# Expert weights past stationary activations, as fp32r high and low parts formed on three engines

## The chip, the cores and the metric

The kernel runs on one core of a Trainium2 chip. The metric is the device time of one execution in microseconds, as the median of several runs.

## The reference

One layer of a hybrid streaming encoder for 1024 prompt frames and 64 frames of a running stream. A recurrent branch and an attention branch are merged and added to x, and then comes the part that the change is about, a mixture of experts. Each of the 1088 rows goes to two of 32 experts. All of it is in float32. Of the mixture the reference says:

```python
def expert_block(args):
    xblk, e = args
    hdn = jax.nn.silu(xblk @ w_gate_e[e]) * (xblk @ w_up_e[e])
    return hdn @ w_down_e[e]
```

The gate and up weights of an expert are 1024 x 512 and the down weights 512 x 1024, so each expert has three matrices of 2 MB.

## The kernel before

The program has stages, each a block of its own with one instruction stream for each engine: `normalize`, `forget_gates`, `attend`, `project`, `recurrent`, `project`, then in `back` the stages `merge`, `route`, `experts` and `combine`. A stage ends when all of its engines have ended.

`route` sorts the rows into slots: a block of 96 slots (`CAP`) holds rows of one expert. There are as many blocks as the register `passes` says, two to a pass; here 16 passes, 32 blocks. `expert_of` names the expert of each block. GpSimd scatters the rows to `slot_x` in device memory, and `combine` later gathers the results from `slot_y`.

`experts` works through the blocks. Everything is fp32. TensorE turns the 96 x 1024 block of x with eight transposes (`turn_x`, L1693), and VectorE copies them out of PSUM (`take_x`, L1748). With the weights as the stationary operand and the 96 columns of xT streaming, 32 products form gate and 32 form up (L1711), both transposed: 128 hidden features by 96 rows, four times. ScalarE takes Silu of gate (L1735), VectorE multiplies with up into hT (L1759). For the down product hT is stationary and the down weights stream, eight products of 512 columns (L1722). ScalarE copies y out of PSUM and sends it to `slot_y` (L1738, L1740).

The order of the work is written by hand, in loops over passes with two blocks in each, by semaphores. Weights and x have two buffers each. SyncE's stream (L1673 to L1682) loads for block b+2: x once x of b+1 is turned, gate and up once the up products of b are done, down once y of b is done. The weights of expert 0 are loaded in `merge` (L1352), those of expert 1 in `route` (L1479).

The helper `product` (L96 to L103) is used in the earlier stages. It multiplies operands that are split into an fp32r high part and an fp32r low part, with three products: high by high, high by low, low by high. There ScalarE rounds the high parts and VectorE or GpSimd forms the low part as the difference.

`alone` increments a semaphore that nobody waits for; it keeps two waits from standing in one instruction.

## Time and profile before

| | us |
|---|---|
| median of 3 runs | 2829.99 |
| lowest, highest | 2828.66, 2830.87 |
| span of the profiled execution, first to last instruction | 2837.0 |
| TensorE busy | 2443.5 (86%) |
| VectorE busy | 887.6 (31%) |
| ScalarE busy | 640.3 (23%) |
| GpSimd busy | 167.9 (6%) |
| granted clock, mean | 0.917 |

The span of the profiled execution is 7.0 us above the median of the runs. Durations of single instructions come from this one execution. A clock of 1.00 is the full rate of TensorE (2.4 GHz) and 0.50 the lower of its two levels (1.2 GHz). Matmuls are pipelined and their ends are modelled, so the distance between two starts tells the rate of a row of them. In the groups the first number after the bar is busy time in us and the second the mean of one in ns; an fp32 matmul leaves two records.

### The profile page before, as it was taken

Reading aid. Unit: us, or ns where it says so; the run is one execution under the profiler, and the core shown is the slowest. Engines: PE = TensorE matmul, PEld = TensorE weight load, DVE = VectorE, ACT = ScalarE, POOL = GpSimd, SP = SyncE. Lnnn points to the kernel's source line nnn. Section 1 sums busy time; section 2 is a strip of 40 time slices with the busy share of each in tenths; the row PEclk is TensorE's granted clock in tenths of the full one; section 3 lists DMA queues with packets and bytes.
Section 4 is the critical chain, followed back from the end, with each engine's and each line's share of the span. In section 5 each row is a group of like instructions: output and inputs, shape, how many; then the busy total and the mean of one; then the engine's idle time right before and its main releaser. Section 6 shows DMA issues by size and latency. Waiting matters only on the chain. (4 is left out here: it accounts for less than half of the span.)

```text
span 2837.0 us, 38540 instructions
## 1 busy us (share of the span) xinstructions
PE 2443.5 (86%) x14272; PEld 2013.2 (71%) x14272; DVE 887.6 (31%) x1415; ACT 640.3 (23%) x1073; POOL 167.9 (6%) x175
## 2 busy tenths in 40 slices
PE   4678979888898998799899579989369999999993
PEld 2666867667686766799788479945258887788772
DVE  5345354544535453211456432111400000000003
ACT  3133222332222321211466321111001100100010
POOL 0111010110101000000111100000100000000002
PEclk9788999999899965899999889999679999999996
DMA  2211120202111010311455431160468888888875
GB/s 89 58 39 32 46 76 1 76 1 76 31 45 54 0 54 8 108 44 30 140 184 161 137 102 44 30 221 0 152 212 326 328 312 317 326 327 325 306 294 200
DMA packets 237268, 376.83 MB, mean 133 GB/s; under 512 B 17840, under 2 KB 125656, under 8 KB 237176
## 3 DMA queue, kind: packets, MB, share of 16 engines
q1 hardware_dynamic: 216008, 302.26, 31.3%
q0 software_dynamic: 17600, 61.18, 6.7%
q10 hardware_dynamic: 3584, 12.58, 1.1%
q14 instruction: 54, 0.44, 0.1%
q8 instruction: 22, 0.36, 0.1%
HBM read 301.60 MB, written 74.39 MB: 133 GB/s over the span
## 5 line engine op out<-in xcount | busy, mean ns | idle before, releaser
L1711 PEld LDWEIGHTS e_gate_ps<-e_xT,e_gate 128*128 128x128 f32 x2048 | 236.3, 194 | 17.1 <-issue 17.1
L1711 PE MATMUL e_gate_ps<-e_xT,e_gate 128*128 128x96 f32 x2048 | 235.7, 276 | 1.1 <-DVE e_xT L1748 1.1
L1711 PE MATMUL e_up_ps<-e_xT,e_up 128*128 128x96 f32 x2048 | 233.9, 275 | 0.0
L1711 PEld LDWEIGHTS e_up_ps<-e_xT,e_up 128*128 128x128 f32 x2048 | 231.3, 192 | 0.0
L1722 PE MATMUL e_y_ps<-e_down,e_hT 128*96 128x512 f32 x512 | 227.4, 597 | 0.0
L1759 DVE TENSOR_TENSOR e_hT<-e_act,e_up_ps 128x384 f32<-128x384 f32 x32 | 17.7, 553 | 649.7 <-PE e_up_ps L1711 649.7
L1248 DVE COPY probsT<-turn_ps 128x512 f32<-128x512 f32 (+4 forms) x232 | 131.5, 567 | 251.5 <-PE turn_ps L1018 228.1
L1038 PEld LDWEIGHTS out_ps<-v_new,probsT 128*128 128x128 f32 x1152 | 162.7, 213 | 61.0 <-DVEq L84 44.2
L101 PE MATMUL proj_ps<-w_qkv_hi,xh 128*128 128x384 f32 x544 | 195.4, 359 | 9.2 <-PEq L285 9.2
L1038 PE MATMUL out_ps<-v_new,probsT 128*128 128x64 f32 x1152 | 183.3, 301 | 20.1 <-DVEq L84 19.0
L1148 ACT ACTIVATE probs_s<-scores,neg_max 128x256 f32<-128x256 f32 (+7 forms) x128 | 95.1, 743 | 447.5 <-DVEq L84 447.1
L103 PE MATMUL proj_ps<-w_qkv_hi,xl 128*128 128x384 f32 x544 | 185.8, 342 | 0.0
L102 PE MATMUL proj_ps<-w_qkv_lo,xh 128*128 128x384 f32 x544 | 185.7, 341 | 0.0
L1722 PEld LDWEIGHTS e_y_ps<-e_down,e_hT 128*96 128x96 f32 x512 | 80.8, 163 | 124.6 <-issue 119.2
L994 PE MATMUL scores<-qkT 65*128 65x512 f32 (+3 forms) x384 | 161.5, 534 | 5.7 <-DVEq L84 4.9
L1018 PE MATMUL turn_ps<-ident,probs_s 128*128 128x128 f32 (+1 forms) x712 | 128.7, 297 | 34.3 <-ACTq L84 26.4
L1234 DVE TENSOR_REDUCE neg_max<-scores 128x1 f32<-128x256 f32 (+7 forms) x128 | 97.0, 758 | 151.5 <-PE scores L996 121.2
L1738 ACT COPY e_y<-e_y_ps 96x1024 f32<-96x1024 f32 x32 | 32.3, 1008 | 462.4 <-PE e_y_ps L1722 462.4
L1387 PE MATMUL m_prod<-m_w_o,mT 128*128 128x512 f32 (+1 forms) x288 | 126.6, 598 | 10.9 <-DMA m_w_o<-w_o 10.9
L1018 PEld LDWEIGHTS turn_ps<-ident,probs_s 128*128 128x128 f32 (+1 forms) x712 | 91.2, 153 | 53.8 <-ACTq L84 38.8
L101 PEld LDWEIGHTS proj_ps<-w_qkv_hi,xh 128*128 128x128 f32 x544 | 105.4, 194 | 10.6 <-issue 9.7
L1387 PEld LDWEIGHTS m_prod<-m_w_o,mT 128*128 128x128 f32 (+1 forms) x288 | 53.0, 187 | 78.9 <-issue 67.7
(344 smaller groups left out, 4113.7 us busy)
## 6 DMA issues: line engine op xcount, KB each, us to landing
e_gate<-w_gate_e SPq DMA_DIRECT2D x32, 2048.0 KB, 9.2
e_up<-w_up_e SPq DMA_DIRECT2D x32, 2048.0 KB, 15.0
e_down<-w_down_e SPq DMA_DIRECT2D x32, 2048.0 KB, 13.5
slot_x<-zrows POOLq DMA_DIRECT2D x48, 440.0 KB, 6.3
e_x<-slot_x SPq DMA_DIRECT2D x33, 384.0 KB, 13.0
w_qkv<-w_in SPq DMA_DIRECT2D x24, 512.0 KB, 9.9
slot_y<-e_y ACTq DMA_DIRECT2D x32, 384.0 KB, 6.2
slot_y<-zrows POOLq DMA_DIRECT2D x24, 352.0 KB, 9.5
```

The source lines that it names most:

```text
L101: nc.tensor.matmul(out, a_hi, b_hi, start=start, stop=False)
L102: nc.tensor.matmul(out, a_hi, b_lo, start=False, stop=False)
L103: return nc.tensor.matmul(out, a_lo, b_hi, start=False, stop=stop)
L994: te.matmul(half(n)[:, c0:c0 + w], qkT[:, h, t * P:(t + 1) * P], qkT[:, 2 + h, c0:c0 + w], start=True, stop=not diagonal)
L1018: last = te.transpose(turn_ps[0:w, bank, s * P:(s + 1) * P], src[:, j * P:j * P + w], g.ident[:, :])
L1038: last = te.matmul(out_ps[:, 0:HD], pt, v_new[:, j, h * HD:(h + 1) * HD], **flags)
L1148: chain(sc.activation(probs[n % 2][:, 0:w], half(n)[:, 0:w], ACT.Exp, bias=neg_max[:, n:n + 1], accum_out=total[:, n:n + 1]), exp_ready)
L1234: chain(v.tensor_reduce(neg_max[:, n:n + 1], half(n)[:, 0:(UNITS[n][1] + 1) * P], X_AXIS, ALU.max, negate=True), max_ready)
L1248: chain(v.tensor_copy(probsT[q % 2][0:rows, 0:len(js) * P], turn_ps[0:rows, m % 2, 0:len(js) * P]), turn_taken[m % 2])
L1387: last = te.matmul(prod[0:rows(t), t % 2, c * BANK:(c + 1) * BANK], g.mT[:, k, t * P:t * P + rows(t)], w_o[:, k, c * BANK:(c + 1) * BANK], ...
L1711: last = te.matmul(out[:, f * CAP:(f + 1) * CAP], weights[u][:, k, f * P:(f + 1) * P], xT[:, k, :], start=(k == 0), stop=(k == KT - 1))
L1722: last = te.matmul(y_ps[:, c * BANK:(c + 1) * BANK], hT[:, f * CAP:(f + 1) * CAP], w.down[u][:, f, c * BANK:(c + 1) * BANK], start=(f == 0 ...
```

## The change

The expert stage is written anew. Each matrix is cut into two pieces of 128 x 2048 values, six per expert: 0 and 1 are gate, 2 and 3 up, 4 and 5 down. Each has one raw buffer (`e_raw0` to `e_raw5`) instead of two. ScalarE rounds a piece to its high part (`high`), and its low part is the difference, formed on VectorE for pieces 0, 1, 3 and 4 and on GpSimd for pieces 2 and 5 (`low`). High and low parts go into a ring of three slots: pieces 0 and 3 use slot 0, pieces 1 and 4 slot 1, pieces 2 and 5 slot 2. Now xT and hT are stationary, also in two parts, and the weights stream 512 columns at a time, twelve fp32r products per piece, 72 per block. Gate and up come out with rows on partitions, so h is turned by four transposes (`turn_h`). x and y have one buffer each.

All loops run over single blocks. In a step TensorE, ScalarE and VectorE take pieces 0 to 3 of block b and then 4 and 5 of block b-1. The weights of the first block are loaded in `merge`; `route` loads none. 31 semaphores of the first two stages are cleared on SyncE in `attend`, to be used again. Unchanged rows between the marks are left out; of the old expert stage, which is printed above, the removed lines are not repeated.

```diff
-        sem = g.sem
+        sem = g.early_sem
...
                 load_qkv(sp, g, 1)
                 load_past_k(0)
+                for done in g.early:
+                    sp.sem_clear(done)
...
-                w.load_in(sp, g, 0, 0)
-                w.load_down(sp, g, 0, 0)
+                for c in range(PIECES):
+                    w.load(sp, g, c, 0)
...
-                w.load_in(sp, g, 1, 1)
-                w.load_down(sp, g, 1, 1)
...
+PIECES, PIECE, RING = 6, 2048, 3
...
+        self.raw = [ctx.enter_context(nc.sbuf_tensor(f"e_raw{c}", [P, PIECE], F32)) for c in range(PIECES)]
+        self.loaded = [g.sem(f"e_loaded{c}") for c in range(PIECES)]
+
+    def load(self, sp, g, c, e):
+
+        half = slice(c % 2 * 2, c % 2 * 2 + 2)
+        if c < 4:
+            w = (g.w_gate_e, g.w_up_e)[c // 2]
+            src = w[0, bass.ds(e, 1)].rearrange("o (a p b) n -> p (o a) (b n)", p=P, b=2)[:, half, :]
+        else:
+            src = g.w_down_e[0, bass.ds(e, 1)].rearrange("o (a p) n -> p (o a) n", p=P)[:, half, :]
+        sp.dma_start(self.raw[c][:, :].rearrange("p (a n) -> p a n", a=2), src).then_inc(self.loaded[c], 16)
...
+        xb = sb("x", [CAP, D])
+        x_hi, x_lo = sb("xT_hi", [P, KT, CAP], F32R), sb("xT_lo", [P, KT, CAP], F32R)
+        act_sb, h_sb = sb("act", [CAP, F_EXP]), sb("h", [CAP, F_EXP])
+        h_hi, h_lo = sb("hT_hi", [P, FT, CAP], F32R), sb("hT_lo", [P, FT, CAP], F32R)
+        y_sb = sb("y", [CAP, D])
+        w_hi, w_lo = ([sb(f"w_{part}{u}", [P, PIECE], F32R) for u in range(RING)] for part in ("hi", "lo"))
...
+                with sp.Fori(0, n * 2 - 1) as i:
+                    e = sp.value_load(expert_of[0:1, bass.ds(i + 1, 1)], min_val=0, max_val=EXPERTS - 1)
+                    sp.wait_ge(x_turned, i + 1)
+                    alone(sp, g)
+                    load_x(i + 1)
+                    for c in range(PIECES):
+                        later = c if c < 4 else c + PIECES
+                        sp.wait_ge(wh_ready, i * PIECES + later + 1)
+                        alone(sp, g)
+                        sp.wait_ge(wl_ready[c % RING], i * 2 + later // RING + 1)
+                        alone(sp, g)
+                        w.load(sp, g, c, e)
...
+                def piece(c, u, at, uses):
+                    pe.wait_ge(wh_ready, at + 1)
+                    alone(pe, g)
+                    pe.wait_ge(wl_ready[u], uses + 1)
+                    alone(pe, g)
+                    for r in range(4):
+                        cols = slice(r * BANK, (r + 1) * BANK)
+                        if c < 4:
+                            k, last_k = c % 2 * 4 + r, KT - 1
+                            out, parts = (gate_ps, up_ps)[c // 2][:, :], (x_hi[:, k, :], x_lo[:, k, :])
+                        else:
+                            k, last_k = c % 2 * 2 + r // 2, FT - 1
+                            out, parts = y_ps[:, r % 2 * BANK:(r % 2 + 1) * BANK], (h_hi[:, k, :], h_lo[:, k, :])
+                        last = product(nc, out, parts, (w_hi[u][:, cols], w_lo[u][:, cols]), k == 0, k == last_k)
+                    last.then_inc(w_used, 1)
+
+                def inner(b, later):
+                    pe.wait_ge(xh_ready, b + 1)
+                    pe.wait_ge(xl_ready, b + 1)
+                    alone(pe, g)
+                    if later:
+                        pe.wait_ge(act_ready, b)
+                        alone(pe, g)
+                    piece(0, 0, b * PIECES, b * 2)
+                    if later:
+                        turn_h(b - 1)
+                    piece(1, 1, b * PIECES + 1, b * 2)
+                    piece(2, 2, b * PIECES + 2, b * 2)
+                    piece(3, 0, b * PIECES + 3, b * 2 + 1)
+
+                def outer(b, u, at, uses):
+                    pe.wait_ge(hh_ready, b + 1)
+                    pe.wait_ge(hl_ready, b + 1)
+                    alone(pe, g)
+                    pe.wait_ge(y_kept, b + 1)
+                    alone(pe, g)
+                    piece(4, u, at, uses)
+                    piece(5, u + 1, at + 1, uses)
...
+                with pe.Fori(0, n * 2 - 1) as i:
+                    inner(i + 1, True)
+                    turn_x(i + 2)
+                    outer(i, 1, i * PIECES + PIECES + 4, i * 2 + 3)
+                turn_h(n * 2 - 1)
+                outer(n * 2 - 1, 0, n * (2 * PIECES), n * 4)
...
+                def high(c, u, b, at, ringed=True):
+                    act.wait_ge(w.loaded[c], b * 16 + 16)
+                    if ringed:
+                        act.wait_ge(w_used, at + 1)
+                    alone(act, g)
+                    sc.copy(w_hi[u][:, :], w.raw[c][:, :]).then_inc(wh_ready, 1)
...
+                def step(b, later):
+                    at = b * PIECES
+                    high(0, 0, b, at)
+                    high(1, 1, b, at + 1)
+                    high(2, 2, b, at + 2)
+                    if later:
+                        keep_y(b - 2, at)
+                    high_h(b - 1)
+                    high(3, 0, b, at + 3)
+                    silu(b)
+                    if later:
+                        store_y(b - 2)
+                    high(4, 1, b - 1, at + 4)
+                    high(5, 2, b - 1, at + 5)
+                    high_x(b + 1)
...
+                    nc.gpsimd.tensor_tensor(w_lo[2][:, :], w.raw[c][:, :], w_hi[2][:, :], ALU.subtract).then_inc(wl_ready[2], 1)
...
+                with pool.Fori(0, n * 2 - 1) as i:
+                    low(2, i * PIECES + PIECES + 2)
+                    low(5, i * PIECES + PIECES + 5)
...
+                with dve.Fori(0, n * 2 - 1) as i:
+                    at = i * PIECES + PIECES
+                    low(0, 0, at)
+                    low(1, 1, at + 1)
+                    low_h(i)
+                    low(3, 0, at + 3)
+                    low(4, 1, at + 4)
+                    hidden(i + 1)
+                    low_x(i + 2)
```

The functions `low` on VectorE and GpSimd wait for the piece's high part and the ring slot; `high_x`, `low_x`, `high_h` and `low_h` split x and h out of PSUM in the same way; `keep_y` copies y and `store_y` sends it.

The first place is SyncE's queue in the expert loop. `e_x_turned` counts turned blocks of x, `e_up_ready` and `e_y_ready` finished products. Before, for the second block of a pass:

```order
L1676 TENSOR_LOAD expert_of
L1676 ISA x2
L1669 ISA [waits e_x_turned]
L1669 DMA e_x1<-slot_x 96x1024
L1632 ISA [waits e_up_ready]
L1632 DMA e_gate1<-w_gate_e 128x8x512
L1633 DMA e_up1<-w_up_e 128x8x512
L1636 DMA e_down1<-w_down_e 128x4x1024 [waits e_y_ready]
```

And now, for the loads into the first raw buffer and the last two (`e_wh_ready` counts rounded pieces, `e_wl_ready` low parts of a ring slot):

```order
L1669 TENSOR_LOAD expert_of
L1669 ISA x2
L1664 ISA [waits e_x_turned]
L1664 DMA e_x<-slot_x 96x1024
L1675 ISA
L1677 ISA [waits e_wh_ready]
L1630 ISA [waits e_wl_ready0]
L1630 DMA e_raw0<-w_gate_e 128x2x1024
...
L1677 REGISTER_ALU [waits e_wh_ready]
L1630 DMA e_raw4<-w_down_e 128x2x1024 [waits e_wl_ready1]
L1675 REGISTER_ALU
L1630 DMA e_raw5<-w_down_e 128x2x1024 [waits e_wh_ready,e_wl_ready2]
```

A load now waits for two conversions of the old piece instead of for TensorE's products, and the loads of buffers 4 and 5 wait for pieces that are converted at the end of the following step.

The second place is ScalarE in the same loop. Before, for one block:

```order
L1735 ACTIVATE e_act<-e_gate_ps 128x384 [waits e_gate_ready]
L1737 ISA [waits e_y_ready]
L1738 COPY e_y0<-e_y_ps 96x1024 [waits e_y_stored0]
L1739 REGISTER_ALU
L1740 ISA [waits e_y_kept]
L1740 DMA slot_y<-e_y0 96x1024
```

And now, from the third piece of the step to its end (`e_loaded` tells that a piece has landed, `e_w_used` counts pieces that TensorE has multiplied):

```order
L1766 CAST e_w_hi2<-e_raw2 128x2048 [waits e_w_used]
L1782 ISA [waits e_w_used]
L1784 COPY e_y<-e_y_ps 96x1024 [waits e_y_stored]
L1774 CAST e_hT_hi<-e_hT_ps 128x384 [waits e_h_turned]
L1764 REGISTER_ALU [waits e_loaded3]
L1766 CAST e_w_hi0<-e_raw3 128x2048 [waits e_w_used]
L1777 REGISTER_ALU
L1778 ACTIVATE e_act<-e_gate_ps 96x512 [waits e_w_used]
L1789 ISA [waits e_y_kept]
L1789 DMA slot_y<-e_y 96x1024
```

The roundings of the weights stand in one queue with Silu, the copy of y and the high parts of h and x.

The third place is TensorE between the up products and the down products. Before:

```order
L1711 MATMUL e_up_ps<-e_xT,e_up0 128x96 [waits e_up_loaded0]
L1711 MATMUL e_up_ps<-e_xT,e_up0 128x96 x31
L1693 MATMUL e_xT_ps<-ident,e_x1 128x96 [waits e_x_loaded1]
L1693 MATMUL e_xT_ps<-ident,e_x1 128x96 x7
L1722 MATMUL e_y_ps<-e_down0,e_hT 96x512 [waits e_y_kept,e_down_loaded0,e_h_ready]
L1722 MATMUL e_y_ps<-e_down0,e_hT 96x512 x7
```

And now (`e_hh_ready` and `e_hl_ready` are the two parts of h):

```order
L1693 MATMUL e_xT_ps<-ident,e_x 128x96 [waits e_x_loaded]
L1693 MATMUL e_xT_ps<-ident,e_x 128x96 x7
L1704 ISA [waits e_hh_ready,e_hl_ready,e_y_kept]
L1706 ISA [waits e_wh_ready]
L101 MATMUL e_y_ps<-e_w_hi1,e_hT_hi 96x512 [waits e_wl_ready1]
L102 MATMUL e_y_ps<-e_w_lo1,e_hT_hi 96x512
L103 MATMUL e_y_ps<-e_w_hi1,e_hT_lo 96x512
L101 MATMUL e_y_ps<-e_w_hi1,e_hT_hi 96x512
```

The turn of the next x stands ahead of the down products as before, and its x comes from the single buffer.

## Rows read from the trace of the kernel before

**Rows 1.** Page, costliest groups, expert stage: busy us, mean ns, idle us before.

```profile
L1711 PE MATMUL e_gate_ps<-e_xT,e_gate 128*128 128x96 f32 x2048 | 235.7, 276 | 1.1 <-DVE e_xT L1748 1.1
L1711 PE MATMUL e_up_ps<-e_xT,e_up 128*128 128x96 f32 x2048 | 233.9, 275 | 0.0
L1722 PE MATMUL e_y_ps<-e_down,e_hT 128*96 128x512 f32 x512 | 227.4, 597 | 0.0
```

**Rows 2.** Windows: length; busy of PE, PEld, DVE, ACT, POOL; clock, DMA share, GB/s.

```profile
2100.00:2760.00 660.00, 660.00 (x4560) 528.29 (x4559) 45.30 (x60) 64.20 (x75) 0.00 (x0) 1.00 0.87 321
```

**Rows 3.** Timeline, expert stage: start, duration, engine, line, names.

```profile
2098.04 7.11 PE L1722 MATMUL e_y_ps<-e_down,e_hT 128*96 128x512 f32 x16
...
2405.80 0.38 SPq L1632 DMA_DIRECT2D e_gate<-w_gate_e  x1
...
2413.50 1.01 ACT L1738 COPY e_y<-e_y_ps 96x1024 f32<-96x1024 f32 x1 [14.49 <-PE e_y_ps L1722]
...
2414.68 0.36 ACTq L1740 DMA_DIRECT2D slot_y<-e_y  x1
...
2427.68 0.55 DVE L1759 TENSOR_TENSOR e_hT<-e_act,e_up_ps 128x384 f32<-128x384 f32 x1 [20.40 <-PE e_up_ps L1711]
2428.29 7.11 PE L1722 MATMUL e_y_ps<-e_down,e_hT 128*96 128x512 f32 x16
...
2780.56 7.11 PE L1722 MATMUL e_y_ps<-e_down,e_hT 128*96 128x512 f32 x16
```

**Rows 4.** Timeline, TensorE: fp32r products at half and at full clock.

```profile
102.12 0.52 PE L102 MATMUL proj_ps<-w_qkv_lo,xh 128*128 128x384 f32 x1
102.44 0.52 PE L103 MATMUL proj_ps<-w_qkv_hi,xl 128*128 128x384 f32 x1
...
300.08 0.33 PE L103 MATMUL proj_ps<-w_qkv_hi,xl 128*128 128x384 f32 x1
300.25 0.33 PE L101 MATMUL proj_ps<-w_qkv_hi,xh 128*128 128x384 f32 x1
```

**Rows 5.** Grouped lines, ScalarE: rounding to fp32r.

```profile
L1115 ACT CAST w_qkv_hi<-w_qkv 128x3072 fp32r<-128x3072 f32 x7 | 19.2, 2737 | 0.0
L694 ACT CAST pr_wp_hi<-pr_w 128x1024 fp32r<-128x1024 f32 x8 | 8.4, 1051 | 73.3 <-PE pr_proj_ps L103 71.1 <-DMA pr_w<-w_rnn_out 2.2
```

**Rows 6.** Grouped lines, VectorE: low parts, two inputs in SBUF.

```profile
L726 DVE TENSOR_TENSOR pr_wp_lo<-pr_w,pr_wp_hi 128x1024 fp32r<-128x1024 f32 x8 | 9.8, 1226 | 3.0 <-ACT pr_wp_hi L694 1.9 <-DVE mT L739 1.1
L751 DVE TENSOR_TENSOR pr_b_lo<-pr_b,pr_b_hi 128x1092 fp32r<-128x1092 f32 x4 | 5.2, 1296 | 7.7 <-ACT pr_b_hi L711 7.7
```

**Rows 7.** Grouped lines, GpSimd: low parts of 3072 columns.

```profile
L910 POOL TENSOR_TENSOR w_qkv_lo<-w_qkv,w_qkv_hi 128x3072 fp32r<-128x3072 f32 x7 | 46.7, 6664 | 596.8 <-ACT w_qkv_hi L1115 596.8
```

**Rows 8.** Windows, two microseconds each, of a burst of weight loads.

```profile
2407.00:2409.00 2.00, 2.00 (x6) 0.72 (x5) 0.29 (x1) 0.00 (x0) 0.00 (x0) 1.00 0.69 195
2415.00:2417.00 2.00, 2.00 (x21) 2.00 (x19) 0.00 (x0) 0.00 (x0) 0.00 (x0) 1.00 1.05 387
2421.00:2423.00 2.00, 2.00 (x20) 2.00 (x20) 0.00 (x0) 0.03 (x1) 0.00 (x0) 1.00 1.04 424
```

**Rows 9.** Timeline, the first turn of x, with the clock at 0.50.

```profile
2077.54 1.54 PE L1693 MATMUL e_xT_ps<-ident,e_x 96*128 96x96 f32 x8 [48.73 <-DMA e_x<-slot_x]
```

**Rows 10.** Windows around two returns of TensorE from idle time.

```profile
1854.00:1856.00 2.00, 1.98 (x3) 0.95 (x4) 0.00 (x0) 0.00 (x0) 0.00 (x0) 0.50 1.05 387
1856.00:1858.00 2.00, 2.00 (x5) 0.94 (x4) 0.00 (x0) 0.00 (x0) 0.00 (x0) 0.72 1.04 385
2084.00:2086.00 2.00, 2.00 (x12) 2.00 (x12) 0.00 (x0) 0.00 (x0) 0.00 (x0) 0.55 0.00 0
```

**Rows 11.** Tile of the down weights, SyncE's register moves, min/median/max ns.

```profile
L1636 SPq MOVE e_down<-w_down_e x30: 29/29/29, 2098.6 to 2737.1; - x30
```

**Rows 12.** Timeline, VectorE and GpSimd at the same time.

```profile
505.55 6.67 POOL L910 TENSOR_TENSOR w_qkv_lo<-w_qkv,w_qkv_hi 128x3072 fp32r<-128x3072 f32 x1 [91.33 <-ACT w_qkv_hi L1115]
...
507.14 5.90 DVE L1213 TENSOR_TENSOR qk_sb<-qk_sb,qk_rstd 128x768 f32<-128x768 f32 x1 [0.23 <-DVE probsT L1248]
```

More of the change, by code:

```diff
@@ L1695, in turn_x, with turn_h @@
                     last.then_inc(x_turned, 1)
+                def turn_h(b):
+                    pe.wait_ge(h_ready, b + 1)
+                    alone(pe, g)
+                    for f in range(FT):
+                        last = te.transpose(hT_ps[:, f * CAP:(f + 1) * CAP], h_sb[:, f * P:(f + 1) * P], g.ident[0:CAP, 0:CAP])
+                    last.then_inc(h_turned, 1)
+                def piece(c, u, at, uses):
[13 more added lines that the diff above has]
+                    last.then_inc(w_used, 1)
@@ new lines, in high_h, with silu, keep_y @@
+                def high_h(b):
+                    act.wait_ge(h_turned, b + 1)
+                    sc.copy(h_view(h_hi), hT_ps[:, 0:FT * CAP]).then_inc(hh_ready, 1)
+                def silu(b):
+                    act.wait_ge(w_used, b * PIECES + RING + 2)
+                    sc.activation(act_sb[:, :], gate_ps[:, :], ACT.Silu).then_inc(act_ready, 1)
+                def keep_y(b, used):
+                    act.wait_ge(w_used, used + RING)
+                    act.wait_ge(y_stored, b * 16 + 32)
+                    alone(act, g)
+                    sc.copy(y_sb[:, :], y_ps[:, :]).then_inc(y_kept, 1)
@@ new lines, in _ @@
+                n = act.value_load(passes[0:1, 0:1], **limits)
+                act.sem_inc(y_stored, 32)
+                high_x(0)
+                for c in range(3):
+                    high(c, c, 0, c, ringed=False)
+                high(3, 0, 0, 3)
+                silu(0)
+                high_x(1)
+                act.wait_ge(wh_ready, 4)
+                act.sem_inc(wh_ready, 2)
+                step(1, False)
+                with act.Fori(0, n * 2 - 2) as i:
+                    step(i + 2, True)
@@ new lines, in _, with low @@
+                high(4, 0, n * 2 - 1, n * (2 * PIECES))
+                high(5, 1, n * 2 - 1, n * (2 * PIECES) + 1)
+                keep_y(n * 2 - 2, n * (2 * PIECES))
+                high_h(n * 2 - 1)
+                store_y(n * 2 - 2)
+                keep_y(n * 2 - 1, n * (2 * PIECES) + 2)
+                store_y(n * 2 - 1)
+                act.wait_ge(y_stored, n * 32 + 32)
+                alone(act, g)
+            @block.gpsimd
+            def _(pool):
+                def low(c, at, ringed=True):
+                    pool.wait_ge(wh_ready, at + 1)
+                    alone(pool, g)
+                    if ringed:
+                        pool.wait_ge(w_used, at + 1)
+                    alone(pool, g)
+                    nc.gpsimd.tensor_tensor(w_lo[2][:, :], w.raw[c][:, :], w_hi[2][:, :], ALU.subtract).then_inc(wl_ready[2], 1)
+                n = pool.value_load(passes[0:1, 0:1], **limits)
+                low(2, 2, ringed=False)
+                pool.wait_ge(wl_ready[2], 1)
+                pool.sem_inc(wl_ready[2], 1)
+                with pool.Fori(0, n * 2 - 1) as i:
+                    low(2, i * PIECES + PIECES + 2)
+                    low(5, i * PIECES + PIECES + 5)
@@ new lines, in _ @@
+                low_x(0)
+                for c in range(2):
+                    low(c, c, c, ringed=False)
+                low(3, 0, 3)
+                hidden(0)
+                low_x(1)
+                dve.wait_ge(wl_ready[1], 1)
+                dve.sem_inc(wl_ready[1], 1)
+                with dve.Fori(0, n * 2 - 1) as i:
[7 more added lines that the diff above has]
+                    low_x(i + 2)
@@ L1764, in combine @@
+                low(4, 0, n * (2 * PIECES))
+                low(5, 1, n * (2 * PIECES) + 1)
+                low_h(n * 2 - 1)
 def combine(nc, g, x1, gates, slots):
@@ L1815, in back @@
                 mixed.close()
-                w.second(nc, g.right)
                 route(nc, g, w, xn2, logits, gates, slots, passes, expert_of)
@@ L1847, in layer, with early_sem @@
     g.sem = lambda name: ctx.enter_context(nc.semaphore(name))
+    g.early, early = [], ExitStack()
+    def early_sem(name):
+        g.early.append(early.enter_context(nc.semaphore(name)))
+        return g.early[-1]
+    g.early_sem = early_sem
     g.slots_cleared = g.sem("slots_cleared")
@@ L1873, in layer @@
             forget_gates(nc, g)
+            early.close()
             attend(nc, g)
```

154 lines of the change are left out of this document (53 added, 101 removed).

## The prediction

> **What bounds the kernel now.** I read the grouped lines first. In the expert stage TensorE runs three groups without a gap: gate, up and down products, 697 us of busy time between them, with 1.1 us of idle time in front [rows 1]. The windows say the same: from 2100 to 2760 us TensorE is busy for all 660 us at granted clock 1.00, while the DMA engines are busy for 0.87 of it and move 321 GB/s [rows 2]. The timeline gives the pace: the first down product starts at 2098.04 and the last at 2780.56, 31 blocks later, so one block takes 22.02 us [rows 3]. So TensorE is the bound, and VectorE, ScalarE and GpSimd have next to nothing to do here. A change that shortens TensorE's part can gain only until another engine, the transfers, or a chain through all of them takes more than 22.02 us.
>
> **What the change takes off TensorE.** An fp32 product of 512 columns makes two records, and 16 of them take 7.11 us, 0.44 us each [rows 3]. The fp32r products elsewhere in this program start every 0.17 us for 384 columns at clock 1.00 and every 0.32 us at 0.50 [rows 4]: one column per cycle (160 and 320 ns), and 10 to 13 ns on top at the full clock. For 512 columns that is 213 + 13 = 226 ns. A piece is 12 products, 2.71 us (5.12 us at half clock); six pieces are 16.3 us. With 8 turns of x and 4 of h (0.1 us each; eight take 1.54 us at half clock, [rows 9]) TensorE has 17.5 us of work per block instead of 22.02. Taken alone that would be worth 4.5 us a block, 140 us in all. The Silu table load in the old loop goes too, but it sat in ScalarE's idle time and is worth nothing.
>
> **What it adds.** Per block, in the new stage:
> ScalarE rounds six pieces. 128x1024 takes 1.05 us and 128x3072 2.74 us, so 128x2048 is 1.89 us by interpolation [rows 5]; the copy of y takes 1.01 us for 1024 columns [rows 3], from which I estimate h, x and Silu at 1.9 us together, so ScalarE has some 14.3 us. VectorE forms four low parts. 1024 columns take 1.226 us and 1092 take 1.296, 1.04 ns a column, so 2048 take 2.29 us [rows 6]. GpSimd forms two. 3072 columns take 6.66 us, so two thirds are 4.44 us [rows 7]. The transfers are 6.29 MB of weights, 0.39 of x and 0.39 of y. With the queue full the engines move 387 to 424 GB/s [rows 8]; at 400 a piece of 1.05 MB takes 2.6 us, x 1.0 us, and all of it 17.7 us. No single sum exceeds 22.02. What counts is whether they overlap.
>
> **They do not, because of the load queue.** SyncE issues loads in program order, and each load waits until both halves of the old piece in its buffer are formed. In the loop the pieces of a step come in the order 0, 1, 2, 3 of block b and then 4, 5 of block b-1, while SyncE's order is 0 to 3 and then 4 and 5. The wait in front of load 4 is for the piece at the end of the next step. So loads 0 to 3 for the next block, whose buffers have long been free, stand behind loads 4 and 5 until the very last low part of the step (piece 5, on GpSimd) is done. Then the queue is empty and everything is asked for at once. I price the loop that this closes, from x landing to the next x landing:
> 1. TensorE turns x: 1.54 us, as in the row at half clock [rows 9].
> 2. It multiplies pieces 4 and 5: 2 x 2.71 = 5.42 us.
> 3. TensorE has idled some 10 us before this, so the clock is down. After such a gap it read 0.50 when work came back at 1854 and rose about 3 us later; where turns of x came first, at 2077.5, it rose only at about 2085.8 [rows 9, 10]. I take the nearer case, 3 us of dense work at half clock, 1.5 us lost.
> 4. ScalarE rounds piece 2, whose ring slot piece 5 has just freed: 1.89 us.
> 5. GpSimd forms its low part: 4.44 us.
> 6. TensorE multiplies piece 2, which frees the slot for piece 5: 2.71 us.
> 7. ScalarE rounds piece 5: 1.89 us. GpSimd forms its low part: 4.44 us.
> 8. SyncE issues load 5, then x. A load begins to move 2.2 us after its issue: one issued at 2405.80 into an empty queue gives half of the full rate for the window from 2407 to 2409, so it began at about 2408.0 [rows 3, 8]. Load 5 takes 2.6 us and x 1.0 us behind it, 0.2 us to signal: 6.0 us.
> 9. Nine hand-overs between engines at 0.15 us, 1.35 us. The rows have 0.06 us (product of h at 2427.68 + 0.55 to TensorE at 2428.29) and 0.17 us (copy of y at 2413.50 + 1.01 to its store at 2414.68) [rows 3].
> The sum is 31.2 us per block. A second loop goes through the weights: load 5, x and loads 0, 1, 2 land 13.8 us after load 5's issue, then steps 4 to 7 (15.4 us) and six hand-overs (0.9 us), 30.1 us. A third stays on TensorE: x turned (1.5), five pieces 4, 5, 0, 1, 2 (13.6), h turned (0.4), clock (1.5), then step 7 (6.3), step 8 (6.0) and hand-overs (0.9), 30.2 us. Three loops within about 1 us of each other: mending one of them alone brings little.
>
> So the forecast is 31.2 - 22.02 = 9.2 us more per block, times 31, 285 us, and about 5 us at the two ends (the first block waits for x and its low part, 1.8 us, and the last is no longer covered at all). That makes 290 us. The profiled span is 2837.0 us, 7 us above the median of the runs; I carry the difference over and take 2830 + 290 = **3120 us**.
>
> **Edits at nothing.** The 31 semaphore clears on SyncE come early, beside the first pair's work; the nearest row, a register move on that queue, takes 29 ns, 0.9 us in all if that cover fails [rows 11]. The loads of expert 1 no longer stand in routing: they ended before the first scatter, so nothing was waiting for them. What this costs later is inside the loop above. In the merge stage the same bytes go out in six loads instead of three.
>
> **Bounds of the unknown terms.** Hand-overs between 0.05 and 0.25 us: 0.9 us either way. Clock: nothing lost (2.2 us less with the turn of x) up to slow for the 8.3 us of the second case (2.7 us more). Rate: 387 to 424 GB/s, 0.3 us either way on step 8. Since the second loop stays when the first shrinks, the low end is 28.5 us per block. The high end, with two of the three against me, is 34.5 us. With the ends: 3030 to 3225 us.
>
> **The lock between VectorE and GpSimd.** VectorE's low parts have two inputs in SBUF, and so have GpSimd's. In the rows a VectorE product of that kind of 768 columns, 0.8 us by 1.04 ns a column, took 5.90 us when it began 1.6 us into GpSimd's subtraction. It ended 0.8 us after that one, which kept its 6.67 us [rows 7, 12]. So the later one waits in full. I count no loss in the sum, because on the chain piece 2 meets VectorE only at the end of piece 1, and low part 3, which waits behind it, is not on the chain. The Trainium skill, SBUF — State Buffer, section "Who interferes with whom", says that the instruction which starts first holds the shared pair and the other blocks fully, whichever engine it is. By that rule GpSimd could wait too, which no row here shows.
>
> **Rivals.**
> - *GpSimd waits as well.* If low part 1 is running when piece 2 comes, step 5 grows by up to 2.29 us: 33.5 us per block, 71 us more, 3190 us. For it: VectorE's low parts 0 and 1 stand right in front, as loads land one piece at a time. Against: piece 2 also waits for piece 5's slot. 15%, inside the range.
> - *The clock stays at its lower level*, or a 512-column fp32r product takes 0.44 us as a 512-column fp32 record does. The third loop then has five pieces at 5.12 us, 25.6 instead of 13.6 + 1.5: 40.7 us per block, 3415 us. For it: a gap of 10 us comes back in each block. Against: in both rows the clock rises after dense work, and here some 11 us of it follow the gap. The Trainium skill, TensorE: Matmul & The Clock Gate, section "HAM oscillation — how this bites in real kernels", describes a kernel that starts every burst cold after a wait for DMA. The rows agree that it starts slow, and that it recovers. 6%.
> - *A shorter loop*: the cycle exists, but rounding and transfers hide better than I see, 26.4 to 28.5 us, around 3000 us. The floor is ScalarE's own 13.4 us up to the end of piece 5 (all but x), 4.4 for its low part and 8.6 until load 0 has landed, 26.4 us. 3%.
> - *Faster.* The load queue keeps ahead: loads 0 to 3 are under way while pieces 4 and 5 are formed. Then the longest sum decides: the shared port, 4 x 2.29 + 2 x 4.44 = 18.0 us, some 19.5 with hand-overs. Below 22.02 the stage gains: 31 x 2.5 less 5 is 73 us, 2757 us. It decides once the queue is no longer empty at a step's end. Against it stands the order of the waits in SyncE's rows. 4%.
> - *Nothing changes*, by two effects that cancel, 1%.
>
> **How the numbers follow.** The forecast has 71%, the rival with the lock 15%, so a range of 3030 to 3225 us holds a little over 80%. A difference of 0.2% (5.7 us) is about what a measurement of this kernel can tell. Slower by more: 71 + 15 + 6 + 3 = 95%. Within: 1%. Faster: 4%.
>
> **What would show it.** In the new profile the pitch of piece 5's products should be 28.5 to 34.5 us. TensorE should be busy for about 60% of the stage, with one gap of some 10 us per block that ends with x landing. All of loads 4, 5, x, 0, 1, 2, 3 should be issued within 7 us or so, and the DMA share should fall from 0.87 to about 0.6. Low parts should read 4.4 us on GpSimd and 2.3 on VectorE, with the third longer. The sum is wrong if loads 0 to 3 are issued before GpSimd ends piece 5, if a rounding is far from 1.9 us, or if the clock reads 0.50 through the dense parts.

## The result, and the profile after

| | before | after |
|---|---|---|
| median, us | 2829.32 (4 runs) | 3158.74 (4 runs, 3157.85 to 3165.23) |
| span of the profiled execution | 2837.0 | 3157.3 |
| TensorE busy | 2443.5 (86%) | 2374.0 (75%) |
| VectorE busy | 887.6 (31%) | 1235.6 (39%) |
| ScalarE busy | 640.3 (23%) | 1025.8 (32%) |
| GpSimd busy | 167.9 (6%) | 455.1 (14%) |
| granted clock, mean | 0.917 | 0.870 |

The changed kernel takes 1.117 times as long (95% interval 1.1155 to 1.1184). That is 329 us more, where the forecast had 290. The time, 3158.7 us, lies inside the range of 3030 to 3225 us.

The window over the expert stage answers [rows 2]; its columns are those of that group.

```profile
2100.00:2760.00 660.00, 412.20 (x1707) 284.30 (x1705) 253.80 (x143) 287.15 (x204) 186.49 (x41) 0.82 0.59 216
```

TensorE is busy for 412 of 660 us, 62%, where it was busy for all of them. The DMA share fell from 0.87 to 0.59 and the clock from 1.00 to 0.82. No engine is busy all the time and the transfers are not either, so what bounds the stage must be a chain of waits.

The waits that end on TensorE between 2100 and 3100 us, and the first of all the waits (engine, line, what it waited for: us in total, times, longest us):

```profile
POOL e_w_lo L1838 <- ACT e_w_hi L1766: 708.2, 61, 19.0
...
PE e_xT_ps L1693 <- DMA e_x<-slot_x: 340.2, 31, 11.8
...
PE e_up_ps L101 <- POOL e_w_lo L1838: 34.8, 30, 1.2
```

TensorE has two waits per block, 11 us for x and 1.16 us for GpSimd. GpSimd itself waits for 708 us, so it is no bound either, though the last of these lines could be read that way. One turn of the loop shows who holds whom. This is the timeline of the profile after, from one landing of x to the next (start, duration, engine, line, names, idle time before it and what ended it); rows that are not on the chain are left out.

```profile
2604.05 1.52 PE L1693 MATMUL e_xT_ps<-ident,e_x 96*128 96x96 f32 x8 [11.07 <-DMA e_x<-slot_x]
...
2605.28 0.72 PE L101 MATMUL e_y_ps<-e_w_hi,e_hT_hi 128*96 128x512 f32 x1
...
2612.95 0.39 PE L101 MATMUL e_gate_ps<-e_w_hi,e_xT_hi 128*96 128x512 f32 x1
...
2613.24 1.91 ACT L1766 CAST e_w_hi<-e_raw 128x2048 fp32r<-128x2048 f32 x1 [0.86 <-PE e_y_ps L103]
...
2615.42 4.60 POOL L1838 TENSOR_TENSOR e_w_lo<-e_raw,e_w_hi 128x2048 fp32r<-128x2048 f32 x1 [18.42 <-ACT e_w_hi L1766]
...
2618.73 5.64 DVE L1857 TENSOR_TENSOR e_w_lo<-e_raw,e_w_hi 128x2048 fp32r<-128x2048 f32 x2 [1.39 <-ACT e_w_hi L1766]
...
2620.17 0.45 PE L101 MATMUL e_up_ps<-e_w_hi,e_xT_hi 128*96 128x512 f32 x1 [1.16 <-POOL e_w_lo L1838]
...
2623.27 1.91 ACT L1766 CAST e_w_hi<-e_raw 128x2048 fp32r<-128x2048 f32 x1 [1.54 <-PE e_up_ps L103]
...
2624.52 5.96 SPq L1630 DMA_DIRECT2D e_raw<-w_down_e  x2
...
2625.45 4.50 POOL L1838 TENSOR_TENSOR e_w_lo<-e_raw,e_w_hi 128x2048 fp32r<-128x2048 f32 x1 [5.43 <-ACT e_w_hi L1766]
...
2631.73 0.34 SPq L1664 DMA_DIRECT2D e_x<-slot_x  x1
...
2632.56 1.15 SPq L1630 DMA_DIRECT2D e_raw<-w_gate_e  x2
...
2634.03 1.13 SPq L1630 DMA_DIRECT2D e_raw<-w_up_e  x2
...
2636.82 1.53 PE L1693 MATMUL e_xT_ps<-ident,e_x 96*128 96x96 f32 x8 [10.88 <-DMA e_x<-slot_x]
```

Read it from the bottom. TensorE idles until x lands at 2636.8. x is issued at 2631.73, behind load 5. The two loads of w_down_e are one row that starts at 2624.52 and ends at 2630.48: load 4 is issued at its start, load 5 at its end, once GpSimd has finished at 2629.95. GpSimd waited for the rounding at 2623.27, this for the products of piece 2 from 2620.17, and they for GpSimd's low part at 2615.42. What released each row stands in a row above it. Loads 5, x and 0 to 3 leave between 2630.1 and 2635.2. Load 4 leaves 5.6 us ahead of load 5. It leaves when VectorE has ended the low part of piece 4 (2618.73 + 5.64 = 2624.37). Until then SyncE stands at load 4, and everything behind it in the queue stands too. This turn takes 32.8 us where a block took 22.02 [rows 3].

The costliest groups of the page (busy us, mean ns, idle us before and what ended it) answer [rows 5 to 7]:

```profile
L1766 ACT CAST e_w_hi<-e_raw 128x2048 fp32r<-128x2048 f32 x192 | 366.3, 1910 | 136.1 <-PE e_y_ps L103 73.3
L1838 POOL TENSOR_TENSOR e_w_lo<-e_raw,e_w_hi 128x2048 fp32r<-128x2048 f32 x63 | 287.8, 4569 | 741.3 <-ACT e_w_hi L1766 741.3
L1857 DVE TENSOR_TENSOR e_w_lo<-e_raw,e_w_hi 128x2048 fp32r<-128x2048 f32 x129 | 327.3, 2556 | 126.4 <-ACT e_w_hi L1766 126.4
```

**Where the 329 us are.** The Silu of a block starts first at 2080.38 and last at 3072.93. The first interval is 20.3 us and the 30 after it 32.41 us on average, 992.6 us in all; before, 31 intervals took 682.5. That is 310 us. From the last Silu to the end are 84.4 us, before 64.2: 20 us more. From the first turn of x to the first Silu are 15.5 us, before 12.8: 3 us more. The sum is 333 us, and the two profiled spans differ by 320.3. The 13 us between them lie ahead of the stage: the first turn of x starts at 2077.5 us before and at 2064.9 after. About 11 of these had gathered by 2016 us, most of them in the attention stage, whose work is the same in both. They differ from one execution to the next: in e8 below, which runs the changed code up to its expert loop, the first turn is only 5.3 us earlier than before, at 2072.2. And the profiled execution of the kernel before was a long one, 7.7 us above the median of its runs, where the one after is 1.4 us below its own.

### The profile page after: what moved, and what is told of

Read it like the earlier page. It is cut to its first block and busy times, and to the rows that moved or that the text cites. A ratio compares the mean times of both kernels' runs of the same rounds, so it can differ in the third digit from the quotient of the medians.

```text
span 3157.3 us, 37568 instructions
## 1 busy us (share of the span) xinstructions
PE 2374.0 (75%) x12096; PEld 1888.2 (60%) x12096; DVE 1235.6 (39%) x1576; ACT 1025.8 (32%) x1315; POOL 455.1 (14%) x238
## 5 line engine op out<-in xcount | busy, mean ns | idle before, releaser
L1766 ACT CAST e_w_hi<-e_raw 128x2048 fp32r<-128x2048 f32 x192 | 366.3, 1910 | 136.1 <-PE e_y_ps L103 73.3
L1838 POOL TENSOR_TENSOR e_w_lo<-e_raw,e_w_hi 128x2048 fp32r<-128x2048 f32 x63 | 287.8, 4569 | 741.3 <-ACT e_w_hi L1766 741.3
L1857 DVE TENSOR_TENSOR e_w_lo<-e_raw,e_w_hi 128x2048 fp32r<-128x2048 f32 x129 | 327.3, 2556 | 126.4 <-ACT e_w_hi L1766 126.4
L1693 PE MATMUL e_xT_ps<-ident,e_x 96*128 96x96 f32 x264 | 49.9, 368 | 387.3 <-DMA e_x<-slot_x 387.3
L1693 PEld LDWEIGHTS e_xT_ps<-ident,e_x 96*128 96x128 f32 x264 | 41.5, 222 | 401.7 <-issue 401.6
L1861 DVE TENSOR_TENSOR e_xT_lo<-e_xT_ps,e_xT_hi 128x768 fp32r<-128x768 f32 x33 | 31.6, 957 | 421.8 <-ACT e_xT_hi L1770 421.8
L1040 PE MATMUL out_ps<-v_new,probsT 128*128 128x64 f32 x1152 | 179.4, 297 | 21.3 <-DVEq L84 20.1
L1770 ACT CAST e_xT_hi<-e_xT_ps 128x768 fp32r<-128x768 f32 x33 | 26.5, 802 | 472.1 <-PE e_xT_ps L1693 472.1
L912 POOL TENSOR_TENSOR w_qkv_lo<-w_qkv,w_qkv_hi 128x3072 fp32r<-128x3072 f32 x7 | 46.7, 6674 | 591.6 <-ACT w_qkv_hi L1117 591.6
L101 PE MATMUL e_up_ps<-e_w_hi,e_xT_hi 128*96 128x512 f32 x256 | 102.4, 400 | 34.8 <-POOL e_w_lo L1838 34.8
L101 PE MATMUL e_y_ps<-e_w_hi,e_hT_hi 128*96 128x512 f32 x256 | 126.3, 493 | 2.6 <-DVE e_hT_lo L1865 2.6
```

The costliest lines, as they stand in the source:

```text
L101: nc.tensor.matmul(out, a_hi, b_hi, start=start, stop=False)
L1040: last = te.matmul(out_ps[:, 0:HD], pt, v_new[:, j, h * HD:(h + 1) * HD], **flags)
L1766: sc.copy(w_hi[u][:, :], w.raw[c][:, :]).then_inc(wh_ready, 1)
L1838: nc.gpsimd.tensor_tensor(w_lo[2][:, :], w.raw[c][:, :], w_hi[2][:, :], ALU.subtract).then_inc(wl_ready[2], 1)
L1857: v.tensor_tensor(w_lo[u][:, :], w.raw[c][:, :], w_hi[u][:, :], ALU.subtract).then_inc(wl_ready[u], 1)
```

## The experiments

The variants were measured in three groups, e1 to e4, e5 to e7, and e8 with e9, each beside its own runs of the kernel before, whose medians were 2827.84, 2827.83 and 2831.14 us. Ratios are to these, that of the changed kernel to 2829.32. The changed kernel itself ran in none of the groups; its 3158.74 us stand for it, and the medians of before say that groups agree within 4 us. The pitch is the mean distance of two Silus, over 20 blocks from the sixth on, in the profiled execution.

| kernel | median, us | ratio, 95% interval | pitch | clock, 2200 to 2700 us |
|---|---|---|---|---|
| after | 3158.74 | 1.1155 to 1.1184 | 32.4 | 0.81 |
| e1, load order | 2791.12 | 0.9857 to 0.9894 | 20.1 | 1.00 |
| e2, six on VectorE | 3069.13 | 1.0835 to 1.0878 | 29.5 | 0.83 |
| e3, e1 and e2 | 2759.62 | 0.9745 to 0.9778 | 18.7 | 0.98 (1.00 up to 2600 us) |
| e4, x early | 3104.10 | 1.0957 to 1.1002 | 30.9 | 0.83 |
| e5, busy gap | 3132.86 | 1.1058 to 1.1095 | 31.7 | 0.97 |
| e6, half low 2 and 5 | 3067.23 | 1.0827 to 1.0863 | 29.6 | 0.80 |
| e7, half loads | 3125.28 | 1.1025 to 1.1101 | 31.2 | 0.83 |
| e8, half low 5 | 3112.86 | 1.0974 to 1.1011 | 30.8 | 0.84 |
| e9, half low 2 | 3109.77 | 1.0964 to 1.1001 | 30.9 | 0.83 |

**e1: the order of the loads.** All else is as in the change. Loads 4 and 5 of block i stand behind x and loads 0 to 3 of block i+1, the order in which the pieces are converted.

```diff
-                with sp.Fori(0, n * 2 - 1) as i:
+                with sp.Fori(0, n * 2 - 2) as i:
...
-                    for c in range(PIECES):
-                        later = c if c < 4 else c + PIECES
...
+                    for c in range(4):
+                        load_w(c, e, i * PIECES + PIECES + c + 1, i * 2 + 2 + c // RING + 1)
+                    for c in (4, 5):
+                        load_w(c, e_down, i * PIECES + PIECES + c + 1, i * 2 + 4)
```

> Only SyncE's queue differs from the changed kernel: loads 4 and 5 of a block stand behind loads 0 to 3 of the next block, in the order in which the raw buffers come free. Theory A (the load queue closes the loop): loads are under way during the whole step, the pitch falls from 32.7 us to 20 to 21 us, bound by a mix of GpSimd's and VectorE's low parts and ScalarE, and the time to 2740 to 2800 us. Theory B (the low parts on GpSimd and the roundings bound the step, whatever the loads do): pitch above 29 us, time above 3050 us.

It took 2791.1 us, 368 us less than the change and 37 (1.3%) less than the kernel before. TensorE, ScalarE, VectorE and GpSimd do the same as in the change; SyncE issues the same loads in another order and reads one more expert number per turn. So the queue order is what made the change slow, and with the queue in order the new arithmetic is worth a small gain. The new order also brings x forward; that part alone is e4, and it is worth 55 of the 368 us. In the window from 2200 to 2700 us the DMA share is 0.96:

```profile
2200.00:2700.00 500.00, 457.49 (x2095) 317.78 (x2096) 313.51 (x175) 349.66 (x249) 227.88 (x51) 1.00 0.96 350
```

What bounds e1 then is not the transfers yet: between 2100 and 2700 us none of its waits ends with a landing, and e3 below moves more bytes per us. Its timeline on ring slot 2 reads:

```profile
2504.76 1.92 ACT L1781 CAST e_w_hi<-e_raw 128x2048 fp32r<-128x2048 f32 x1 [1.56 <-PE e_up_ps L103]
2506.95 4.61 POOL L1853 TENSOR_TENSOR e_w_lo<-e_raw,e_w_hi 128x2048 fp32r<-128x2048 f32 x1 [5.46 <-ACT e_w_hi L1781]
...
2511.70 0.44 PE L101 MATMUL e_y_ps<-e_w_hi,e_hT_hi 128*96 128x512 f32 x1 [0.58 <-POOL e_w_lo L1853]
2514.80 1.91 ACT L1781 CAST e_w_hi<-e_raw 128x2048 fp32r<-128x2048 f32 x1 [1.65 <-PE e_y_ps L103]
2516.99 4.59 POOL L1853 TENSOR_TENSOR e_w_lo<-e_raw,e_w_hi 128x2048 fp32r<-128x2048 f32 x1 [5.43 <-ACT e_w_hi L1781]
...
2521.72 0.45 PE L101 MATMUL e_up_ps<-e_w_hi,e_xT_hi 128*96 128x512 f32 x1 [1.15 <-POOL e_w_lo L1853]
2524.83 1.91 ACT L1781 CAST e_w_hi<-e_raw 128x2048 fp32r<-128x2048 f32 x1 [1.53 <-PE e_up_ps L103]
```

Rounding, low part on GpSimd, products, and again for the other piece of the slot: from 2504.76 to 2524.83, 20.07 us, and the pitch is 20.1. Each row was released by the row before it.

**e2: all six low parts on VectorE**, with the change's load order.

```diff
-                with pool.Fori(0, n * 2 - 1) as i:
-                    low(2, i * PIECES + PIECES + 2)
-                    low(5, i * PIECES + PIECES + 5)
...
                     low(1, 1, at + 1)
+                    low(2, 2, at + 2)
                     low_h(i)
```

> VectorE forms all six low parts, GpSimd none; the load queue is as in the changed kernel. Theory A: the loop through the load queue stays, two low parts on it take 2.3 us instead of 4.6, and VectorE's queue gives a part of that back: pitch about 30 us, time about 3075 us. Theory B (GpSimd is the cause): the loss against the kernel before goes away, time below 2900 us.

It took 3069.1 us, 90 less than the change. Two low parts of 2.29 us stand in the loop in place of 4.60 and 4.50, 4.5 us less; the pitch fell by 2.9. The other 1.6 us come back in two places, as in e6 below. The products of piece 2 start 1.23 us after its low part ends (0.15 in the change), as TensorE is not free sooner, and from the end of low part 5 to the turn of x it is 7.63 us (6.96).

**e3: both edits.**

> Both edits: loads in the order in which buffers come free, and all six low parts on VectorE. Theory A: pitch 18.4 to 20 us, near the 17.7 us that the transfers need, time 2700 to 2760 us, 30 to 50 us below the first edit alone. If the lock between VectorE and GpSimd costs nothing once the loads keep ahead, the two are equal.

It took 2759.6 us, 32 us less than e1 and 2.4% less than the kernel before. It beats both kernels of this case, and e2's 90 us shrank to 32 as e1's order leaves less to gain. The profiled execution took 2746.3 us, 13 below the median, so the pitch of 18.7 us is that of a short one. Its waits between 2200 and 2700 us that end on ScalarE's rounding, for the gate weights (the same wait for the up and the down weights is 15.7 and 14.3 us):

```profile
ACT e_w_hi L1781 <- DMA e_raw<-w_gate_e: 35.2, 48, 1.1
```

The last Silu of e3 starts at 2659 us, so the windows of the two are compared up to 2600 us, e1 first:

```profile
2200.00:2600.00 400.00, 366.13 (x1677) 254.41 (x1678) 250.62 (x140) 279.86 (x199) 182.31 (x41) 1.00 0.97 352
...
2200.00:2600.00 400.00, 386.95 (x1795) 273.24 (x1794) 334.63 (x192) 301.36 (x215) 0.00 (x0) 1.00 1.03 377
```

At 377 GB/s and with ScalarE waiting for landings the transfers bound e3. That GpSimd's slot loop bounded e1, at 352 GB/s, fits this: without GpSimd the pitch went from 20.1 to 18.7 and a wait for transfers took its place. The first six intervals after the first take 17.9 us each, and from 2100 to 2160 us TensorE is busy for all 60 us: that is near the 17.5 us of work that the forecast gave it.

**e4: x early.** The load of the next x stands ahead of loads 4 and 5; nothing else moves.

```diff
                     for c in range(PIECES):
+                        if c == 4:
+                            sp.wait_ge(x_turned, i + 2)
+                            alone(sp, g)
+                            load_x(i + 2)
```

> Only the load of x moves: it is issued ahead of loads 4 and 5 instead of behind them, so x lands while GpSimd forms piece 5. Of the three loops of the prediction this takes away the first and the third and leaves the second, through load 0. Theory A with three nearly equal loops: pitch 0.5 to 1.5 us shorter, time 3110 to 3145 us. If the loop through x were the only long one, it would give the 4 us and more between issue and landing, below 3040 us.

It took 3104.1 us, 55 less than the change and 6 below the range expected. The wait of TensorE for x is gone, and another has come:

```profile
ACT e_w_hi L1767 <- DMA e_raw<-w_gate_e: 186.4, 32, 11.9
```

This is the forecast's second loop, load 5 and then loads 0, 1 and 2. Its pitch is 30.9 where the forecast had 30.1, and that still held 1.0 us for x, which e4 takes out of it too. So this loop was priced some 1.8 us short: from the issue of load 5 to the rounding of piece 2 are 13.4 us on average where loads without x were given 12.8, and the steps from there to the next load 5 take 17.4 where they were given 16.3. Taking x out of the first loop gives 1.5 us per block, because the second stands right behind it.

**e5: the gap filled.** Forty fp32 products of 128 columns, whose result nobody reads, stand in front of the turn of x.

```diff
                     inner(i + 1, True)
+                    for _ in range(40):
+                        te.matmul(idle_ps[:, 0:P], g.ident[:, :], g.ones[:, :], start=True, stop=True)
                     turn_x(i + 2)
```

> The changed kernel, with 40 fp32 products of 128 columns of two constants between the up products and the turn of x, into a PSUM bank that nobody reads. They fill about 8.7 us of TensorE's idle time. If the gap costs the clock and the clock lies on the loop through x (theory A, step 3 at 1.5 us, 2.2 us in the trace), the turn of x and pieces 4 and 5 run at 1.00 and the pitch falls until the loop through load 0 bounds it, which the run with x early puts at 30.4 to 30.9 us: 1 to 2 us less per step, time 3095 to 3130 us. If the clock is beside the loop, the time stays within 8 us of the changed kernel's 3159.

It took 3132.9 us, 26 less, at clock 0.97: a miss, 3 us above the range expected. The turn and pieces 4 and 5 went from 8.45 to 7.5 us on average, and 0.2 us of that went to later waits. In 16 of the 31 turns of the loop the filler kept the clock at 1.00 throughout. One of them:

```profile
2338.63 1.17 PE L1694 MATMUL e_xT_ps<-ident,e_x 96*128 96x96 f32 x8 [1.64 <-DMA e_x<-slot_x]
...
2344.95 0.40 PE L103 MATMUL e_y_ps<-e_w_hi,e_hT_lo 128*96 128x512 f32 x1
2345.71 0.45 PE L101 MATMUL e_gate_ps<-e_w_hi,e_xT_hi 128*96 128x512 f32 x1 [0.36 <-DVE e_w_lo L1860]
```

At full clock the turn and the 24 products take 6.55 us, and then TensorE waits for the low part of piece 0, whose load has only just landed: the loop through load 0 bounds these turns, as was expected. In the other 15 turns the clock fell to 0.50 about when x was turned, or while the down products ran. The windows of one such turn:

```profile
2526.00:2528.00 2.00, 0.29 (x3) 0.23 (x3) 0.00 (x0) 0.00 (x0) 0.00 (x0) 1.00 1.02 330
2528.00:2530.00 2.00, 2.00 (x13) 1.67 (x13) 0.16 (x1) 0.80 (x1) 0.00 (x0) 0.92 1.03 412
2530.00:2532.00 2.00, 2.00 (x6) 1.25 (x6) 0.80 (x1) 1.62 (x1) 0.00 (x0) 0.50 1.02 410
```

That is the miss: from one turn of x to the next the undisturbed kind takes 31.4 us on average and the other 31.9.

**e6, e8, e9: less work in GpSimd's low parts.** In the loop e6 forms only the first half of the columns of both low parts, e8 of piece 5 alone and e9 of piece 2 alone; the other half is left out.

```diff
-                    low(2, i * PIECES + PIECES + 2)
-                    low(5, i * PIECES + PIECES + 5)
+                    low(2, i * PIECES + PIECES + 2, cols=PIECE // 2)
+                    low(5, i * PIECES + PIECES + 5, cols=PIECE // 2)
```

> Leaves out half of GpSimd's work: in the loop it forms only the first 1024 of 2048 columns of the low parts of pieces 2 and 5, the rest keeps old values. Theory A has both of these low parts on all three loops, 4.5 us each: pitch 4.2 to 4.7 us shorter, about 28 us, time 3010 to 3035 us. If only the last one (piece 5, ahead of the loads) is on the chain: 2.2 us shorter, about 3090 us. If neither: no change.

It took 3067.2 us, 2.8 us less per block, between the two theories. I took this to mean that the third loop, TensorE's own order, had come up, and tried the two apart:

> GpSimd forms only half of the columns of piece 5's low part in the loop (2.2 us less); piece 2's is whole again. Theory (two loops share the step: the one through the turn of x and both low parts, 32.0 us, and TensorE's own order 4, 5, 0, h, 1, 2 and then piece 5, which holds low part 5 but not low part 2, about 31.5 us): 2.2 us per block less, pitch 29.8 us, 3158.7 - 69 = 3090 us, 3080 to 3100. Rival (both low parts count alike, and some other bound of 29.3 us stopped the kernel in which both were halved): the same, 3090 us. This run alone does not tell them apart, its pair does.

> GpSimd forms only half of the columns of piece 2's low part in the loop (2.2 us less); piece 5's is whole again. Theory (TensorE's own order is the second loop, and low part 2 is not in it): when the half is saved the turn of x comes no earlier than TensorE's order lets it, 0.4 to 0.8 us per block less, pitch 31.3 to 31.6 us, 3134 to 3146 us, and TensorE's wait for GpSimd before piece 2 is gone. Rival (both low parts count alike): 2.2 us per block less, 3090 us. Rival (low part 2 is hidden wholly): 3158 us.

Neither came out as I expected: e8 at 3112.9 us, above its 3080 to 3100, saves 1.7 us of pitch instead of 2.2, and e9 at 3109.8 saves 1.6 us instead of 0.4 to 0.8. The timelines say why. Means of 21 to 23 turns between 2100 and 2800 us, from the starts of the instructions, in us:

| part of the loop | after | e8 | e9 | e6 |
|---|---|---|---|---|
| turn of x | 1.23 | 1.23 | 1.23 | 1.23 |
| pieces 4 and 5 | 7.22 | 7.75 | 6.85 | 7.34 |
| rounding of piece 2, with its hand-overs | 2.47 | 2.47 | 2.47 | 2.47 |
| low part 2 | 4.60 | 4.59 | 2.40 | 2.40 |
| from its end to the products of piece 2 | 0.15 | 0.15 | 1.02 | 1.02 |
| these, and the rounding of piece 5 | 5.29 | 5.29 | 5.25 | 5.25 |
| low part 5 | 4.50 | 2.35 | 4.50 | 2.35 |
| from its end to the next turn of x | 6.96 | 6.91 | 7.11 | 7.55 |
| sum | 32.42 | 30.74 | 30.84 | 29.62 |

Of low part 2, 2.20 us are taken away and 0.87 come back, because the products of piece 2 then wait for TensorE's piece 1 and not for GpSimd. The third loop is there, and it is 1.3 us behind the first. That could have been read before the run: TensorE's wait for GpSimd in the profile after is 1.16 us, and little more than that can be saved. The other 0.4 us that e9 saves are in pieces 4 and 5, the clock again. Of low part 5 all 2.15 us are saved; what e8 lacks is in pieces 4 and 5, which is the clock, below. In e6 loads 4 and 5 come closer together, and the last part grows by 0.6 us.

**e7: half of each weight load.** In the loop each load brings half of its piece; the other half is left out.

```diff
-                        w.load(sp, g, c, e)
+                        w.load(sp, g, c, e, part=1)
```

> Leaves out half of each weight load in the loop (the first of two 128x1024 halves is loaded, the other keeps old values), so a load moves 0.52 MB in 1.3 us. Theory A with the loop through x as the longest: only load 5 stands ahead of x, so 1.3 us less per step, time 3110 to 3130 us, although half of the traffic is gone. If the loop through loads 5, 0, 1 and 2 were the longest: 3 to 5 us less, 3000 to 3060 us. If DMA bandwidth bounded the step, the loss against the kernel before would mostly go.

It took 3125.3 us, as expected. Half of the bytes (126 GB/s, DMA share 0.37) gave 1.2 us of 32.4, 1.0 of them between the end of low part 5 and the turn of x (5.97 us for 6.96). Of all the weights that move, only load 5 is on the chain, with x, which was loaded whole, behind it.

## Why the prediction was right, and what it missed

**The mechanism** stood as forecast. The queue order closes the loop, e1 opens it and the loss is gone. The signs named for it are there: a gap of 11 us (10 forecast) that ends with x landing, TensorE busy for 62% (60), a DMA share of 0.59 (0.6), low parts of 4.57 and 2.29 us (4.4 and 2.3) with the third longer. Loads 0 to 3 were not issued before GpSimd's end. One sign was off: all the loads should have left within 7 us, and load 4 leaves 5.6 us ahead, so that they take 10.6.

**The sum** was 31.2 us and the turns take 32.4. By the forecast's steps, with its nine hand-overs of 0.15 us where they belong:

| steps | forecast | measured |
|---|---|---|
| 1 to 3, turn, pieces 4 and 5, clock | 8.46 | 8.45 |
| 4, rounding, two hand-overs | 2.19 | 2.47 |
| 5, low part 2, one hand-over | 4.59 | 4.75 |
| 6 and 7, products and rounding, two hand-overs | 4.90 | 5.29 |
| 7, low part 5 | 4.44 | 4.50 |
| 8, load 5 and x, four hand-overs | 6.60 | 6.96 |

Two terms were too small. A hand-over between engines was priced at 0.15 us from a product of h and a copy of y [rows 3]; here it is 0.27 to 0.29 us from TensorE to ScalarE and from ScalarE to GpSimd (2613.24 + 1.91 to 2615.42), and 0.15 us only from GpSimd on. And step 8 took 0.4 us more than its 6.60: between 2300 and 2700 us load 5 lands 5.3 us after its issue on average where the forecast had 5.0 (its 0.2 us to signal stand on no row), and x lands 1.4 us behind it where it had 1.0. One thing that step 8 left out is that x is not issued right behind load 5: it starts 1.25 us after that row ends (2630.48 to 2631.73), with the loop's turn on SyncE between them. In e4 x is issued 0.34 us behind the load in front of it and lands 0.9 us behind it, so the late issue may be what makes 1.0 into 1.4; no run has it alone.

**The ends** were the term that was furthest off. The forecast had 5 us for both; they cost 23. Most of it is the drain, which it named ("the last is no longer covered at all") and did not price. In the profile after:

```profile
3090.24 1.52 PE L1693 MATMUL e_xT_ps<-ident,e_x 96*128 96x96 f32 x8 [10.43 <-DMA e_x<-slot_x]
...
3101.58 0.71 PE L101 MATMUL e_y_ps<-e_w_hi,e_hT_hi 128*96 128x512 f32 x1 [2.60 <-DVE e_hT_lo L1865]
...
3108.99 1.01 ACT L1784 COPY e_y<-e_y_ps 96x1024 f32<-96x1024 f32 x1 [8.74 <-PE e_y_ps L103]
```

After the last Silu TensorE waits once more for an x that nobody needs, multiplies the down pieces of block 30, and then, after a wait for h, those of block 31. The last copy of y starts 36.1 us after the last Silu; before it was 14.9 us. The other way, the forecast charged the first interval with 31.2 us, and it took 20.3. Together: 30 x 1.2 = 36 more, 11 less, 18 more at the ends makes 43, and the forecast was 39 too low.

**The clock.** The 1.5 us of step 3 and the slow turn of x are right on average (first row of the table), for a reason with more spread than I gave it: pieces 4 and 5 take 6.6 us in one turn and 7.9 in another, after gaps of 10.6 to 11.8 us in all of them. Against the 6.55 us that the same work takes at full clock (the turn from 2338.63 in e5) the clock costs 1.9 us per block, where the forecast had 2.2 for step 3 and the slow turn together. The rival in which the clock stays low is out. In the turn shown above the windows read:

```profile
2606.00:2608.00 2.00, 2.00 (x7) 1.25 (x6) 0.96 (x1) 1.75 (x2) 0.00 (x0) 0.50 1.02 406
2608.00:2610.00 2.00, 2.00 (x7) 1.33 (x6) 1.26 (x1) 0.56 (x1) 0.00 (x0) 0.55 1.04 414
2610.00:2612.00 2.00, 2.00 (x10) 1.41 (x9) 1.03 (x1) 1.54 (x1) 0.00 (x0) 1.00 1.02 406
```

It is back at its upper level 6 us after x landed. There a product of 512 columns starts every 0.23 us, the forecast's 226 ns.

**The lock** cost the chain nothing, as the sum had it. In the turn shown above VectorE's pair from 2618.73 takes 5.64 us where two in a row take 4.49 (2069.20 to 2073.69): its first one began while GpSimd was at piece 2 and takes 1.15 us longer, off the chain. GpSimd's own low parts read 4.50 or 4.60 us in the loop, so the 15% rival did not happen. But two rows, in the first two blocks, show that it can wait. The first:

```profile
2072.92 5.18 POOL L1838 TENSOR_TENSOR e_w_lo<-e_raw,e_w_hi 128x2048 fp32r<-128x2048 f32 x1 [18.16 <-ACT e_w_hi L1766]
```

VectorE had begun at 2069.20 and its two low parts ended at 2073.69; GpSimd took 5.18 us (5.20 at 2092.99, the second row, with VectorE at work until 2093.79), 0.6 to 0.7 us over its usual time, which is most of the 0.77 us that they overlapped. With [rows 12], where VectorE came second and waited, both directions are now seen. By the rule of the Trainium skill, SBUF — State Buffer, section "Who interferes with whom", the one that starts first holds the pair and the other is blocked, whichever it is; these rows agree.

**The faster rival**, that the load queue keeps ahead, was given 19.5 us per block and 2757 us. e1 is that case: 20.1 us and 2791 us. Its bound was taken to be the shared port (18.0 us of low parts); in fact it is ring slot 2, with 20.07 us around it. And "three loops within 1 us, mending one alone brings little" held: x taken out gives 1.5 us of pitch (e4), the clock 0.7 (e5), low part 2 at half 1.6 (e9). Mending the order, which is in all three, gives 12.3.

## What to carry to other kernels

In a software-pipelined loop, write down for each issue queue the order in which its waits come true, not the order in which the code lists the buffers: one wait that comes true at the end of the next step holds back everything behind it, however free those buffers are. A stage in which no engine and no transfer is at its limit, as here, is likely to be such a loop; find it by walking the releases backwards until the same instruction comes round, and put the order right before any duration on it. Price a shortened link by the wait that it ends (here 1.16 us), not by its own length, and price the drain: a stage that is pipelined one block deeper pays for it once at the end.
